# Moving three group norms and two weight rows of the output stage into the last key group of a hybrid attention layer

## The chip, the cores and the metric

One Trainium2 chip, all eight NeuronCores. Each core works on its own 256 of the 2048 tokens and on a copy of all keys and values that it computes itself, so no core waits for another. The time is device microseconds of the slowest core. The kernel before was timed in three runs; one more execution was profiled, and the trace used here is that of its slowest core, core 0.

## What is computed

```python
mod = silu(c) @ w_ada + b_ada               # six vectors: shift, scale, gate of mixer and FFN
h = rms_norm(x, g_norm_mix) * (1 + scale_a) + shift_a
qa, ka, va, qb, kb, vb, f_logit = split(h @ w_in)
ya = swa_sink_attention(qa, ka, va, sinks, slopes)              # 8 heads, window of 128
yb = forgetting_attention(qb, kb, vb, log_sigmoid(f_logit + b)) # 8 heads, causal over 2048
y = concatenate([rms_norm(ya, g_grp_a), rms_norm(yb, g_grp_b)])
x = x + gate_a * (y @ w_out)
h = rms_norm(x, g_norm_ffn) * (1 + scale_f) + shift_f
g, u = split(h @ w_gate_up)
x = x + gate_f * ((silu(g) * u) @ w_down)
return rms_norm(x, g_final)
```

Everything is float32. x is 2048 x 1024, y has 2 x 512 columns, the FFN is 2816 wide. A "y group" below is one of the two halves of y (`ya` or `yb`, 512 columns) for one of a core's two token tiles of 128: four groups in all.

## The kernel before

**Exact products from split operands.** A float32 product is made from two parts of each operand: a high part (a ScalarE copy into the rounded type) and a low part (the difference, made by VectorE or GpSimd). `split_product` (lines 83 to 87) issues three matmuls: high x high, high x low, low x high. So each weight that TensorE reads has first been loaded by SP's DMA queue, copied by ScalarE and subtracted by VectorE (GpSimd in the first stage).

**Two stages with a barrier.** `stage_mix` (line 309) computes both attentions up to the unnormalized y in SBUF; `nc.all_engine_barrier()` (line 1729) follows; `stage_output` (line 1290) does norms, w_out, residual and FFN.

**The order in stage_mix** is written out by class `Plan`: a list of items by tick. Each tick has at most one dense product job, and every engine walks through the same list (`plan.items`) and does its own part of each item, in the list's order. The last key group (g = 3) has base tick 60: value jobs at ticks 60 to 63 and 68 to 71, key jobs at 64 to 67 and 72 to 75. Its four attention units (one pair of heads each, token tile 0 only) start at ticks 69, 71, 75 and 77. A unit is a chain: scores (TensorE, L767), logits and minimum (VectorE, L1105, L1125), exp (ScalarE, L956), transposes (TensorE, L782), high part (ScalarE, L945), low part (VectorE, L1244), products with v (TensorE, L802), sum (VectorE, L1138), combine (TensorE, L811), and the update of y (VectorE, L1177 to L1194). Token tile 1 of y is complete after key group 1, and `ya` after the first units; only `yb` of tile 0 needs the last key group. Within a tick the order is: eviction of the job before, sums and outputs, transposes, scores, the job, products, combine, splits, logits, exp, and then what `extra` lists. Three PSUM banks (`acc`, NACC = 3) are handed out in rotation to all jobs in the list's order; a job waits until the third job before it was read (`bank_of`, L646). GpSimd makes the low parts of w_in (L611) and adds the causal mask to a unit's bias rows (item "mk", L641); SP's last DMA of the stage loads rows 0 to 2 of w_out (row t: input features 128t to 128t + 127) into `raw0` (L600).

**stage_output** treats all its weights as panels of up to 128 x 3072: three of w_out (rows 0 to 2, 3 to 5, 6 and 7), then gate and up panels of 384 FFN columns in turn, then w_down. A panel is loaded into one of three raw buffers, copied by ScalarE (`split`, L1520 to L1525), and subtracted by VectorE (L1610 to L1615); SP loads panel n when the low part of panel n - 3 is made (L1386). At the stage's start ScalarE and VectorE make the squares of the four y groups (L1529, L1618), a root and a reciprocal, and VectorE scales all four (L1624). TensorE transposes y (L1408), ScalarE and VectorE split the transposes into `t_hi`, `t_lo` with the group's gains (L1538, L1631), and TensorE multiplies with w_out, first for token tile 0, then for tile 1 (L1439 to L1444); the transposes of the new x of tile 0 come in front of the last panel of tile 1. The queue of VectorE is, in this order:

```python
for n in range(NM):                          # NM = 3 panels of w_out
    split(n + 1)
    for e in range(min(TX, n * GROUPS), min(TX, (n + 1) * GROUPS)):
        low_y(e)
split(NM + 2)                                # low parts of the first gate and up panel
...
dve.wait_ge(x_in, 16)
residual(0, gate_row[0], S_["mix"], S_["mixed"], S_["x1"])
```

The residual of a token tile (L1646, L1648) is followed by the norm on ScalarE (L1548, L1552), the scaling of x (L1671), TensorE's transposes (L1408), scaling and shift (L1656), high part (L1544) and low part (L1663) of the FFN's input. The first four FFN products are gate and up of tile 0, then gate and up of tile 1.

Of the kernel before, what the change touches and what calls it, by code (L numbers as in the profile page):

```python
# [6 lines left out]
F32 = mybir.dt.float32  # L7
# [5 lines left out]
P = 128  # L13
# [76 lines left out]
class Ahead:  # L90


    def __init__(self, k, stack):
        self.raw0 = k.sbuf("o_raw0", [P, DT * FW], F32, stack)
        self.raw_in = k.sem("o_raw_in0")
# [11 lines left out]
class Plan:  # L107
# [4 lines left out]
    def __init__(self):  # L112
# [138 lines left out]

        out = []
        for k in range(NT):
# [6 lines left out]
            out += [("rt", at_[k]) for at_ in [self.rt_at] if k in at_]  # L260
            out += [("T", q) for q in t_at.get(k, [])]
# [14 lines left out]
        for item in out:  # L276
# [7 lines left out]
            elif item[0] == "rt":  # L284
                self.acc.append(("rt", item[1]))
# [9 lines left out]
        for item in out:  # L295
# [7 lines left out]
            elif open_k and item[0] in ("C", "G", "rt"):  # L303
# [5 lines left out]
def stage_mix(k, d, y, gate_row, ahead, base):  # L309
# [64 lines left out]
    rden = at("at_inv", [P, NU, 2])  # L374
    assert top[0] <= 229368, top[0]


    with ExitStack() as st:
# [9 lines left out]
            "f_act logit_ready zero_set g_ready nf_ready nf_saved mask_in masked late_acc gate_bias_in")  # L388
# [109 lines left out]
    with nc.Block() as block:  # L498
        @block.sync
        def _(sp):  # L500
# [66 lines left out]
            for item in plan.items:  # L567
# [26 lines left out]
                elif item[0] == "gate_bias":  # L594
                    sp.wait_ge(E["h_lo_slow"], 2 * (plan.NH - plan.FAST))
                    for vec in (2, 5):
# [4 lines left out]
                         d["w_out"].rearrange("o (t p) n -> p (o t) n", p=P)[:, 0:KG, :]).then_inc(ahead.raw_in, 16)  # L601

        @block.gpsimd
        def _(pool):
# [11 lines left out]
            for item in plan.items:  # L616
# [11 lines left out]
                elif item[0] == "hl":  # L628
# [6 lines left out]
                    last.then_inc(E["h_lo_slow"], 1)  # L635
                elif item[0] == "mk":
# [8 lines left out]
        def _(pe):  # L645
# [208 lines left out]
        def _(act):  # L854
# [53 lines left out]
            for item in plan.items:  # L908
                if item[0] == "sq":
                    square(item[1])  # L910
                elif item[0] == "rs":
                    root(item[1])
                elif item[0] == "w":
# [52 lines left out]
                elif item[0] == "fa":  # L966
# [7 lines left out]
                    nc.scalar.activation(lsoft[:, :, :], lsoft[:, :, :], ACT.Ln, bias=1.0).then_inc(E["f_act"], 1)  # L974

        @block.vector
        def _(dve):
# [163 lines left out]
            def output(u):  # L1141
# [48 lines left out]
                if last_group:  # L1190
                    dve.wait_ge(E["job_free"], n + 1)
                    for hd in range(2):
                        part = y[:, s, col[hd]:col[hd] + HD]
                        nc.vector.tensor_scalar(part, part, inv[:, hd:hd + 1], None, ALU.mult)  # L1194
# [18 lines left out]
            for item in plan.items:  # L1213
# [9 lines left out]
                elif item[0] == "nw":  # L1223
                    newton(item[1])
                elif item[0] == "ev":
# [64 lines left out]
def stage_output(k, d, y, gate_row, ahead):  # L1290
# [22 lines left out]
    with ExitStack() as st:  # L1313
        raw = [ahead.raw0] + [k.sbuf(f"o_raw{s}", [P, DT * FW], F32, st) for s in range(1, NRAW)]
        split_slot = lambda s: [k.sbuf(f"o_{part}{s}", [P, DT * FW], F32R, st) for part in ("hi", "lo")]
        slots = [split_slot(s) for s in range(NSPLIT - 1)]
        t_hi, t_lo = k.sbuf("in_t_hi", [P, DT, OWN], F32R, st), k.sbuf("in_t_lo", [P, DT, OWN], F32R, st)
# [499 lines left out]
```

## Time and profile before

| | us |
|---|---|
| three runs, sorted | 694.64, 705.95, 708.97 |
| median | 705.95 |
| profiled execution | 697.65 |
| its span on the slowest core, core 0 | 695.8 |
| spans of the eight cores | 678.5 to 695.8 |

The span runs from the first to the last instruction of the core; the 1.85 us beyond it lie around it. Durations below come from the profiled execution. PE is TensorE, PEld its weight loads, DVE VectorE, ACT ScalarE, POOL GpSimd, SPq the queue of DMA issues of SyncE. L85 is line 85 of the kernel before.

### The profile page before, as it was taken

To read this page: it belongs to the slowest core of one execution; us is meant where nothing else is said; L and a number is where in the kernel's file an instruction comes from. 1 tells how busy PE (TensorE), PEld (TensorE's weight loads), DVE (VectorE), ACT (ScalarE), POOL (GpSimd) and SP (SyncE) were. 2 spreads that over 40 slices of the span, in tenths; PEclk is the share of its full clock that TensorE was granted. 3 is DMA by queue.
4 is the path that set the end of the run, shared out by engine and by line. 5 is a ranking of instruction groups with operands and counts; after the bars stand their busy time and mean duration, and the time that the engine had idled before them with its cause. 6 is when DMAs were issued, how large, how long until landed. Compare 5 with 4: busy or idle time off the path is not lost. (4 is left out here: it accounts for less than half of the span.)

```text
span 695.8 us, 10083 instructions; the slowest of 8 cores (678.5 to 695.8 us)
## 1 busy us (share of the span) xinstructions
PE 594.5 (85%) x3717; PEld 537.9 (77%) x3717; DVE 412.9 (59%) x829; ACT 321.4 (46%) x593; POOL 223.8 (32%) x169
## 2 busy tenths in 40 slices
PE   2458866897998999999989979567899999999995
PEld 1358856787897897988978868455899999997884
DVE  0883579743783479675865554785555555357324
ACT  4037565683772556646543231463244444364321
POOL 3006145147983866757382732000000000000000
PEclk9659887998998999999999989769899999999999
DMA  8988944719497376615355670099135553467301
GB/s 246 329 252 268 313 147 130 234 49 317 146 285 221 85 267 211 231 44 200 99 174 182 186 254 1 2 323 310 61 99 183 181 195 120 139 236 246 146 1 60
DMA packets 46694, 124.79 MB, mean 179 GB/s; under 512 B 3710, under 2 KB 23606, under 8 KB 45494
## 3 DMA queue, kind: packets, MB, share of 16 engines
q1 hardware_dynamic: 46646, 124.15, 55.7%
q8 instruction: 30, 0.49, 0.3%
q14 instruction: 18, 0.15, 0.1%
HBM read 123.02 MB, written 1.11 MB: 178 GB/s over the span
## 5 line engine op out<-in xcount | busy, mean ns | idle before, releaser
L611 POOL TENSOR_TENSOR w_lo<-w_raw,w_hi 128x512 fp32r<-128x512 f32 (+1 forms) x84 | 118.1, 1433 | 183.8 <-ACT w_hi L877 183.8
L1614 DVE TENSOR_TENSOR o_lo<-o_raw,o_hi 128x3072 fp32r<-128x3072 f32 (+2 forms) x24 | 74.1, 3089 | 42.7 <-ACT o_hi L1524 42.7
L85 PE MATMUL p_acc<-h_halves,w_hi 128*128 128x256 f32 (+1 forms) x232 | 83.5, 360 | 10.3 <-DVE v_b L1239 7.2
L85 PE MATMUL p_acc<-w_hi,h_halves 128*128 128x264 f32 (+2 forms) x272 | 82.6, 304 | 9.0 <-DVE q_b L1236 5.2
L85 PE MATMUL o_bank<-o_hi,in_t_hi 128*128 128x384 f32 (+1 forms) x256 | 84.9, 331 | 3.0 <-DVE in_t_lo L1663 3.0
L86 PE MATMUL o_bank<-o_lo,in_t_hi 128*128 128x384 f32 (+1 forms) x256 | 83.1, 325 | 0.0
L87 PE MATMUL o_bank<-o_hi,in_t_lo 128*128 128x384 f32 (+1 forms) x256 | 83.1, 324 | 0.0
L86 PE MATMUL p_acc<-w_lo,h_halves 128*128 128x264 f32 (+2 forms) x272 | 79.4, 292 | 0.0
L86 PE MATMUL p_acc<-h_halves,w_hi 128*128 128x256 f32 (+1 forms) x232 | 79.1, 341 | 0.0
L87 PE MATMUL p_acc<-w_hi,h_halves 128*128 128x264 f32 (+2 forms) x272 | 79.1, 291 | 0.0
L87 PE MATMUL p_acc<-h_halves,w_lo 128*128 128x256 f32 (+1 forms) x232 | 78.9, 340 | 0.0
L1524 ACT ACTIVATE o_hi<-o_raw 128x3072 fp32r<-128x3072 f32 (+2 forms) x24 | 61.2, 2557 | 30.4 <-PE o_bank L87 22.6
L85 PEld LDWEIGHTS p_acc<-w_hi,h_halves 128*128 128x128 f32 x272 | 53.9, 198 | 15.3 <-DVE q_b L1236 5.5
L945 ACT ACTIVATE pt<-p_tp 128x512 fp32r<-128x512 f32 x56 | 33.4, 597 | 62.1 <-PE p_tp L782 62.1
L85 PEld LDWEIGHTS p_acc<-h_halves,w_hi 128*128 128x128 f32 x232 | 46.7, 201 | 18.8 <-DVE v_b L1239 8.0
L1105 DVE CUSTOM_DVE_ANT_0 prob<-p_sc,bias 128x512 f32<-128x512 f32 (+1 forms) x64 | 37.2, 619 | 38.7 <-POOL bias L641 33.3
L86 PEld LDWEIGHTS p_acc<-w_lo,h_halves 128*128 128x128 f32 x272 | 54.0, 199 | 0.0
L87 PEld LDWEIGHTS p_acc<-w_hi,h_halves 128*128 128x128 f32 x272 | 53.9, 198 | 0.0
L85 PEld LDWEIGHTS o_bank<-o_hi,in_t_hi 128*128 128x128 f32 x256 | 48.8, 190 | 3.2 <-issue 3.2
L956 ACT ACTIVATE prob<-prob,at_max_neg 128x512 f32<-128x512 f32 (+1 forms) x64 | 42.1, 660 | 17.9 <-DVE at_max_neg L1125 13.5
L87 PEld LDWEIGHTS p_acc<-h_halves,w_lo 128*128 128x128 f32 x232 | 46.3, 199 | 4.7
L86 PEld LDWEIGHTS p_acc<-h_halves,w_hi 128*128 128x128 f32 x232 | 46.7, 201 | 3.4
(185 smaller groups left out, 1300.2 us busy)
## 6 DMA issues: line engine op xcount, KB each, us to landing
o_raw<-in_w_gate_up SPq DMA_DIRECT2D x12, 1536.0 KB, 8.2
w_raw<-in_w_pan SPq DMA_DIRECT2D x34, 512.0 KB, 5.8
tokens<-in_w_ada SPq DMA_DIRECT2D x32, 512.0 KB, 7.1
bias<-nf_rows SPq DMA_DIRECT2D x24, 512.0 KB, 7.9
o_raw<-in_w_down SPq DMA_DIRECT2D x7, 1536.0 KB, 6.8
x_half<-in_x_half SPq DMA_DIRECT2D x9, 1024.0 KB, 7.4
ada<-in_w_ada SPq DMA_DIRECT2D x16, 512.0 KB, 14.6
tokens<-in_x_tok SPq DMA_DIRECT2D x16, 512.0 KB, 10.7
```

Of the source, the lines that this page charges most:

```text
L85: nc.tensor.matmul(out, a_hi, b_hi, start=first, stop=False)
L86: nc.tensor.matmul(out, a_hi, b_lo, start=False, stop=False)
L87: return nc.tensor.matmul(out, a_lo, b_hi, start=False, stop=last)
L611: last = nc.gpsimd.tensor_tensor(w_lo[:, slot, rows, 0:w], raw_part(n)[:, rows, :], f32(w_hi[:, slot, rows, 0:w]), ALU.subtract)
L945: nc.scalar.activation(pt[q % 2][:, :, 0, :], tp[q % 2][:, :].rearrange("p (j q) -> p j q", q=P), ACT.Copy)\
L956: nc.scalar.activation(prob[u % 2][:, hd, 0:w], prob[u % 2][:, hd, 0:w], ACT.Exp, bias=m_neg[:, u, hd:hd + 1], scale=-1.0, accum_out=dn[:, ...
L1105: last = nc.vector.tensor_tensor_reduce(out=prob[u % 2][:, hd, 0:w], in0=sc[hd][:, 0:w], in1=bias[u % 3][:, hd, 0:w], scale=1.0, scalar=-4 ...
L1524: nc.scalar.activation(parts(n)[0], part(raw[n % NRAW], n), ACT.Copy).then_inc(w_hi_ready, 1)
L1614: nc.vector.tensor_sub(lo, whole, hi).then_inc(w_lo, 1)
```

## The change

In the last key group (ticks counted from its base, 60):

- y groups 2 and 3 (tile 1) and 0 (`ya` of tile 0) are squared by ScalarE at tick 61 (item "yq"); the root is formed from logarithm and exponential (tick 62, "yr") with a Newton step on VectorE (tick 63, "yw"). At ticks 73, 74, 75 VectorE scales a group ("ys"); at ticks 74, 75, 76 TensorE transposes it into a bank of the rotation, ScalarE makes the high parts and VectorE the low parts ("yt").
- Rows 0 and 1 of w_out are split at ticks 75 and 76 ("wo"): high part by ScalarE, low part by GpSimd. SP's queue gets one more DMA at its end, rows 3 to 5 of w_out into `raw1`, behind a wait for the last of the rows of w_ada.
- ScalarE loads the table for the square root at the end of the stage.

In the output stage:

- Only group 1 (`yb` of tile 0) is left to be normed, transposed and split. TensorE starts with rows 0 and 1 of w_out for both tiles, then transposes group 1, and takes the other rows: row 2 for both tiles, rows 3 to 7 for tile 0, rows 3 to 5 and half of 6 and 7 for tile 1, the transposes of x of tile 0, and the other half.
- The low parts of the first gate and up panel (`BY_POOL`) are made by GpSimd; VectorE goes from the last panel of w_out to the residual of tile 0. ScalarE makes the high part of the up panel behind the norm of tile 0.
- SBUF addresses of the output stage are written by hand, and panels are waited for through `low_done` (VectorE's count or GpSimd's).

The core of the diff:

```diff
@@ Plan @@
+        self.EARLY_Y = [2, 3, 0]
+        self.yt_at = {base[3] + 14 + i: i for i in range(3)}
+        for i in range(3):
+            extra[base[3] + 1].append(("yq", i))
+            extra[base[3] + 13 + i].append(("ys", i))
+        extra[base[3] + 2].append(("yr",))
+        extra[base[3] + 3].append(("yw",))
+        for r in range(2):
+            extra[base[3] + 15 + r].append(("wo", r))
...
+            out += [("yt", at_[k]) for at_ in [self.yt_at] if k in at_]
             out += [("T", q) for q in t_at.get(k, [])]
             out += [("S", u) for u in range(self.NU) if at[u] == k]
@@ stage_mix: SyncE, GpSimd, TensorE @@
+            sp.wait_ge(E["late_acc"], DT * len(plan.LATE))
+            sp.dma_start(ahead.raw1[:, 0:KG * D].rearrange("p (t c) -> p t c", c=D),
+                         d["w_out"].rearrange("o (t p) n -> p (o t) n", p=P)[:, KG:2 * KG, :]).then_inc(ahead.raw1_in, 16)
...
+                elif item[0] == "wo":
+                    r = item[1]
+                    pool.wait_ge(E["wo_hi"], r + 1)
+                    nc.gpsimd.tensor_tensor(ahead.wo_lo[r][:, :], ahead.raw0[:, r * D:(r + 1) * D], f32(ahead.wo_hi[r][:, :]), ALU.subtract)
...
+                elif item[0] == "yt":
+                    i = item[1]
+                    slot, rows = y_rows(i)
+                    bank = bank_of(A["yt", i])
+                    pe.wait_ge(E["y_scaled"], i + 1)
+                    for q, t in enumerate(rows):
+                        last = nc.tensor.transpose(bank[:, q * P:(q + 1) * P], y[:, slot, t * P:(t + 1) * P], k.ident[:, :])
+                    last.then_inc(E["job_done"], 1)
@@ stage_mix: ScalarE @@
+                elif item[0] == "yq":
...
+                    nc.scalar.activation(ahead.y_sq[:, i, :], group_y(i), ACT.Square,
+                                         accum_out=y_ss[:, i:i + 1]).then_inc(E["y_sq"], 1)
+                elif item[0] == "yr":
...
+                elif item[0] == "yt":
...
+                    act.wait_ge(E["job_done"], n + 1)
+                    for q, t in enumerate(rows):
+                        last = nc.scalar.activation(ahead.t_hi[:, t, slot * P:(slot + 1) * P], acc[n % NACC][:, q * P:(q + 1) * P],
+                                                    ACT.Copy, scale=k.cols[:, V_GGRP + t:V_GGRP + t + 1])
+                    last.then_inc(E["yt_hi"], 1)
+                elif item[0] == "wo":
...
+                    nc.scalar.activation(ahead.wo_hi[r][:, :], ahead.raw0[:, r * D:(r + 1) * D], ACT.Copy).then_inc(E["wo_hi"], 1)
@@ stage_mix: VectorE @@
+                elif item[0] == "ys":
+                    i = item[1]
+                    dve.wait_ge(E["y_inv"], 1)
+                    nc.vector.tensor_scalar(group_y(i), group_y(i), y_rstd[:, i:i + 1], None, ALU.mult).then_inc(E["y_scaled"], 1)
+                elif item[0] == "yt":
...
+                    dve.wait_ge(E["yt_hi"], i + 1)
+                    for q, t in enumerate(rows):
+                        cols = slice(slot * P, (slot + 1) * P)
+                        last = nc.vector.scalar_tensor_tensor(ahead.t_lo[:, t, cols], acc[n % NACC][:, q * P:(q + 1) * P],
...
+                    last.then_inc(E["job_free"], 1)
@@ stage_output: SyncE, TensorE @@
-                for n in range(1, NP):
+                for n in range(2, NP):
...
-                        sp.wait_ge(w_lo, n - NRAW + 1)
+                        low_done(sp, n - NRAW)
...
+                for i in (1, 0):
+                    mixed_rows(i, range(0, READY))
+                pe.wait_ge(S_["y_scaled"], 1)
+                group_transposes(0, y)
+                for i in (1, 0):
+                    mixed_rows(i, range(READY, KG))
+                mixed_rows(0, range(KG, 2 * KG))
+                mixed_rows(0, range(2 * KG, DT))
+                mixed_rows(1, range(KG, 2 * KG))
+                mixed_rows(1, range(2 * KG, DT), [0])
+                x_transposes(0)
+                mixed_rows(1, range(2 * KG, DT), [1])
@@ stage_output: ScalarE @@
+                split(1)
+                act.wait_ge(S_["y_sq_dve"], 1)
+                nc.scalar.activation(root[:, 0:1], ssq[:, 0:1], ACT.Sqrt, bias=k.eps[:, 0:1], scale=1.0 / WA).then_inc(S_["y_root"], 1)
+                split(2)
+                high_y(0)
+                split(NM + 1)
                 for i in range(NT):
                     norm(i)
-                    if i:
+                    if i == 0:
+                        split(NM + 2)
+                    else:
                         nc.scalar.preload_act_table_set("silu_and_others")
                         silu(0, 0)
@@ stage_output: GpSimd, VectorE @@
+            @block.gpsimd
+            def _(pool):
+                for n in BY_POOL:
+                    pool.wait_ge(w_hi_ready, n + 1)
+                    whole, hi, lo = to_split(n)
+                    nc.gpsimd.tensor_tensor(lo, whole, f32(hi), ALU.subtract).then_inc(w_lo_pool, 1)
...
-                for n in range(NM):
-                    split(n + 1)
-                    for e in range(min(TX, n * GROUPS), min(TX, (n + 1) * GROUPS)):
-                        low_y(e)
-                split(NM + 2)
+                split(2)
+                low_y(0)
+                split(NM)
```

with `BY_POOL = (NM, NM + 1)` and `READY = 2`.

## Rows read from the trace of the kernel before

**Rows 1.** The page's chain of waits: share of the span by engine.
```profile
PE 27%; DVE 4%; ACT 2%; DMA 2%; issue 1%
```

**Rows 2.** Busy time by stretches: the columns name engines; then granted clock, DMA share, GB/s.
```profile
436.00:449.40 13.40, 8.67 (x50) 6.80 (x49) 10.00 (x34) 4.20 (x12) 0.00 (x0) 0.80 0.00 0
...
505.40:550.00 44.60, 44.60 (x252) 44.41 (x253) 22.10 (x17) 20.17 (x17) 0.00 (x0) 0.96 0.43 142
```

**Rows 3.** VectorE in order of time, the seam and the output stage's start.
```profile
448.83 0.42 DVE L1194 TENSOR_SCALAR y<-y,at_inv 128x64 f32<-128x64 f32 x2
449.93 0.70 DVE L1618 CUSTOM_DVE_ANT_0 o_bank<-y 128x512 f32<-128x512 f32 x1 [0.68 <-PEq L1729]
...
453.06 1.68 DVE L1624 TENSOR_SCALAR y<-y,o_inv 128x512 f32<-128x512 f32 x4
...
458.77 2.15 DVE L1631 SCALAR_TENSOR_TENSOR in_t_lo<-o_tp,cols,in_t_hi 128x128 fp32r<-128x128 f32 x8
...
478.46 3.36 DVE L1614 TENSOR_TENSOR o_lo<-o_raw,o_hi 128x3072 fp32r<-128x3072 f32 x1 [2.65 <-ACT o_hi L1524]
481.74 0.69 DVE L1646 TENSOR_TENSOR o_bank<-o_bank,gate_row 128x512 f32<-128x512 f32 x1
...
483.79 0.69 DVE L1648 TENSOR_TENSOR x<-o_bank,x 128x512 f32<-128x512 f32 x1
```

**Rows 4.** ScalarE in order of time, output stage.
```profile
455.37 2.15 ACT L1538 ACTIVATE in_t_hi<-o_tp,cols 128x128 fp32r<-128x128 f32 x8
...
469.65 2.77 ACT L1524 ACTIVATE o_hi<-o_raw 128x3072 fp32r<-128x3072 f32 x1 [4.56 <-DMA o_raw<-in_w_gate_up]
475.66 2.77 ACT L1524 ACTIVATE o_hi<-o_raw 128x3072 fp32r<-128x3072 f32 x1 [3.23 <-DMA o_raw<-in_w_gate_up]
```

**Rows 5.** TensorE in order of time, output stage.
```profile
461.76 0.78 PE L85 MATMUL o_bank<-wo_hi,in_t_hi 128*128 128x512 f32 x1
...
481.79 0.39 PE L86 MATMUL o_bank<-wo_lo,in_t_hi 128*128 128x512 f32 x1
482.02 0.39 PE L87 MATMUL o_bank<-wo_hi,in_t_lo 128*128 128x512 f32 x1
487.03 1.97 PE L1408 MATMUL o_tp<-ident,y 128*128 128x128 f32 x8 [4.63 <-DVE y L1671]
...
501.36 1.04 PE L1408 MATMUL o_tp<-ident,y 128*128 128x128 f32 x8
505.39 0.50 PE L85 MATMUL o_bank<-o_hi,in_t_hi 128*128 128x384 f32 x1 [2.99 <-DVE in_t_lo L1663]
```

**Rows 6.** ScalarE in order of time, last key group.
```profile
367.50 0.38 ACT L938 ACTIVATE v_b<-p_acc 128x256 fp32r<-128x256 f32 x1 [4.99 <-PE p_acc L87]
...
414.15 1.04 ACT L877 ACTIVATE w_hi<-w_raw 128x1024 fp32r<-128x1024 f32 x1
...
434.59 0.71 ACT L956 ACTIVATE prob<-prob,at_max_neg 128x512 f32<-128x512 f32 x1
```

**Rows 7.** VectorE in order of time, last key group.
```profile
429.92 0.42 DVE L1239 TENSOR_TENSOR k_b<-p_acc,k_b 128x256 fp32r<-128x256 f32 x1 [1.64 <-ACT k_b L938]
...
431.78 0.69 DVE L1105 CUSTOM_DVE_ANT_0 prob<-p_sc,bias 128x512 f32<-128x512 f32 x1
...
437.57 0.69 DVE L1244 TENSOR_TENSOR pt<-p_tp,pt 128x512 fp32r<-128x512 f32 x1
```

**Rows 8.** GpSimd in order of time, first stage.
```profile
181.91 7.09 POOL L611 TENSOR_TENSOR w_lo<-w_raw,w_hi 128x512 fp32r<-128x512 f32 x4
...
417.74 4.99 POOL L641 TENSOR_TENSOR bias<-bias,mask 128x512 f32<-128x512 f32 x4
```

**Rows 9.** SyncE's queue of DMA issues, output stage.
```profile
458.88 23.33 SPq L1388 DMA_DIRECT2D o_raw<-in_w_gate_up  x5
```

**Rows 10.** VectorE in order of time, first stage.
```profile
181.96 2.33 DVE L1266 SCALAR_TENSOR_TENSOR late_sum<-tokens,c_act,late_sum 128x1024 f32<-128x1024 f32 x1
...
413.00 1.28 DVE L1266 SCALAR_TENSOR_TENSOR late_sum<-tokens,c_act,late_sum 128x1024 f32<-128x1024 f32 x1
```

More of the change, by code:

```diff
@@ L374, in stage_mix, with y_rows @@
     rden = at("at_inv", [P, NU, 2])
+    y_ss, y_var, y_rstd, y_rt, y_neg_half, y_more_half = (at("y_" + n, [P, 4]) for n in ("sum", "var", "rstd", "tmp", "neg_half", "more_half"))
+    group_y = lambda i: y[:, plan.EARLY_Y[i] // 2, plan.EARLY_Y[i] % 2 * WA:(plan.EARLY_Y[i] % 2 + 1) * WA]
+    def y_rows(i):
+        n = plan.EARLY_Y[i]
+        return n // 2, range(n % 2 * (DT // 2), (n % 2 + 1) * (DT // 2))
     assert top[0] <= 229368, top[0]
@@ L1193, in output @@
                         part = y[:, s, col[hd]:col[hd] + HD]
[L1194 removed]
+                        last = nc.vector.tensor_scalar(part, part, inv[:, hd:hd + 1], None, ALU.mult)
+                    last.then_inc(E["y_done"], 1)
             def forget(g):
@@ L1435, in _ @@
-                for e in range(TX):
-                    pe.wait_ge(S_["y_scaled"], 2 * (group(e)[0] + 1))
-                    group_transposes(e, y)
-                for i in range(NT):
-                    for n, (t0, nt) in enumerate(mix_rows):
-                        if i == NT - 1 and n == NM - 1:
-                            x_transposes(0)
-                        pe.wait_ge(S_["t_lo"], i * GROUPS + (t0 + nt - 1) // QT + 1)
-                        row_products(n, i, t_hi, t_lo, S_["mix"], DT)
+                            last = split_product(nc, bank[2 * i + half][:, :], act_hi[:, t, i * P:(i + 1) * P],
+                                                 act_lo[:, t, i * P:(i + 1) * P], hi[:, j, cols], lo[:, j, cols],
+                                                 t == 0, t == FT - 1)
@@ new lines, in row_products, with mixed_rows @@
+                        if t0 + nt == FT:
+                            last.then_inc(S_["down"], 1)
+                    return last
+                def mixed_rows(i, rows, halves=range(2)):
+                    for half in halves:
+                        cols = slice(half * HW, (half + 1) * HW)
+                        for t in rows:
+                            if t >= READY:
+                                low_done(pe, t // KG)
+                            if i == 0 and t >= DT // 2:
+                                pe.wait_ge(S_["t_lo"], 1)
+                            hi, lo = wo_row(t)
+                            last = split_product(nc, bank[2 * i + half][:, :], t_hi[:, t, i * P:(i + 1) * P],
+                                                 t_lo[:, t, i * P:(i + 1) * P], hi[:, cols], lo[:, cols], t == 0, t == DT - 1)
+                        if rows.stop == DT:
+                            last.then_inc(S_["mix"], 1)
```

178 lines of the change are left out of this document (110 added, 68 removed).

## The prediction

> **What bounds the kernel now.** I read the chain of waits first, then the busy time by stretches, then the order of time engine by engine around the seam between the two stages. The chain is mostly TensorE, the other engines together have a third of its share [rows 1], and from 505.4 us TensorE is busy without a gap [rows 2]. So a gain must come from the part in which TensorE waits, and what is won before 505.39 is kept to the end: behind it the two kernels do the same work in the same order. The seam has two such parts. In the last 13.4 us of the first stage TensorE works 8.67 us, half-empty because the last two attention units run as a chain through all engines [rows 2]. Then the output stage: its first product starts 12.5 us after the last VectorE instruction of the first stage (448.83 + 0.42 = 449.25, to 461.76), and TensorE stands still again for 4.63 us before the transposes at 487.03 [rows 3, 5]. The reader is to see why in VectorE's rows: the residual of 481.74 reads banks whose products were done long before, but it stands in the queue behind the low part of an FFN panel at 478.46, which had waited 2.65 us for ScalarE, which had waited 3.23 us for the transfer [rows 3, 4]. Of the stretch from 449.25 to the restart at 505.39, 56.14 us, the change wants a part back.
>
> **The change, step by step: the first stage.** Three squares and six small steps on 128x3 come into ticks 61 to 63. ScalarE idles 4.99 us before 367.50, waiting for TensorE [rows 6], and three squares of 512 columns (about 0.6 us each, since a 512-column pass at 434.59 takes 0.71) fit there; the small ones put ScalarE back by about 1.3 us at a place where VectorE has idle time. I cost all of it at nothing; without the cover it is some 4 us.
> In ticks 73 to 76 each of the three groups costs VectorE a scaling (1.68 for four, 0.42), TensorE four transposes (1.04 for eight, 0.52), ScalarE four copies and VectorE four low parts (2.15 for eight, 1.08 each) [rows 3 to 5]; two rows of w_out cost ScalarE 1.04 each [rows 6] and GpSimd two times 1.25 each [rows 8]. All together, one behind the other: 3 x (0.42 + 0.52 + 1.08 + 1.08) + 2 x 1.04 = 11.4 us, GpSimd aside. That is the upper end; the lower end is TensorE's own 1.6.
> Walked through the queues: group 0 fits in front of 429.92, where VectorE idles 1.64 us [rows 7], and costs TensorE's order 0.5. Group 1's transposes cost 0.5 more, and its four low parts stand on VectorE in front of the logits of the third unit: their start goes from 431.78 to about 433.55 [rows 7]. The third scaling comes only behind those logits, at about 435.9; so group 2 is transposed at 436.4, copied by ScalarE until 438.0, and the exp of the third unit, which stood at 434.59, waits behind it in ScalarE's queue. Behind the exp comes the second row of w_out, 1.04, and only then, at 440.7, the first high part of that unit, so VectorE's low part of 437.57 comes at 441.3 [rows 6, 7]. From there on everything is one chain to 449.25, so the first stage ends **3.75 us later**, at 453.0. I take this value, not an end, because it follows the queues.
> Other queues: GpSimd's mask addition for the fourth unit, done by 422.73 before [rows 8], now stands behind the first w_out row (from 433.5), so it ends at about 438.5; its reader comes at 441.9, so it costs nothing with 3.4 us to spare. SP's second w_out transfer is the last of its stage, and nothing is behind it. ScalarE's table load moves into the wait before the barrier.
>
> **The output stage**, counted from the end of the first stage (barrier 0.68 as before [rows 3]). TensorE starts at 0.7 with 24 products of the two ready rows. Products of 512 columns start 0.23 apart at the upper clock level, 2.4 GHz (24 in 5.5 us, 12 in 2.7); TensorE comes out of a stretch granted 0.80, and the first products of the old stage took twice as long (0.78 against 0.39, the level of 1.2 GHz) [rows 2, 5], so I add 1.8 for the first eight: 24 in 7.3 us. Then four transposes (8.5), row 2 (11.2), rows 3 to 5 of token tile 0 (15.3) and rows 6, 7 (18.1). The low parts they need are there: row 2 at 4.1, rows 3 to 5 at 8.1 (loaded already in the first stage; 2.77 high, 3.36 low), the last y group at 10.7, rows 6, 7 at about 14 [rows 3, 4]. So the 11 us in which TensorE waited for the first transposed group and its weights go.
> The residual of tile 0 is no longer behind an FFN panel: it ends at 19.4. From the residual's end to TensorE's transposes the old kernel took 2.55 us (484.48 to 487.03), so x is ready at 22.0, and TensorE, busy with tile 1 until 23.6, does not wait. From transposes to the next product it took 4.03 (501.36 to 505.39) [rows 3, 5]: the first gate product starts at 27.6 and ends at 31.8 (24 products of 384 columns at three quarters of 0.23).
> What is late next is GpSimd. It makes the low parts of the first gate and up panel, 128x3072 each, which cost VectorE 3.36. The nearest row is the mask additions with nothing beside them, four of 512 columns in 4.99: 7.5 us a panel. The other end is 7.09 for four: 10.6 [rows 8]. I take 7.5. The gate panel's transfer is issued at 4.1 and lands 10.8 later, as before (458.88 to 469.65): 14.9; the up panel 6.0 after it (475.66) [rows 4, 9]. ScalarE makes the high part until 17.7, GpSimd the low part until 25.2; up: high part after the norm, 23.7, low part until **32.8**. The up product waits 1.0 for it, ends at 37.0, and the restart of 505.39 comes 4.03 later, at **41.0**.
> GpSimd's slower row has a cause in the trace: while it took 7.09, VectorE ran additions with two SBUF tensors, and these took 2.33 in place of 1.28 [rows 8, 10]. In the 15 us that count here, VectorE's instructions have a PSUM operand (residual, scaling of h, low part of h), save one short scaling of x.
> The Trainium skill, "GPSIMD Engine Reference", sections 4.1 and 8, advises against just this: elementwise work belongs on VectorE, about twice as fast, and GpSimd shares its SBUF interfaces with VectorE, contended by VectorE instructions with two SBUF inputs or in a two-port mode. The trace agrees (3.36 against 7.5; 2.33 against 1.28). By my rows the move holds the up product back by 1.0 us; if the contention that the rule names reached these two instructions, the time would be that of rival (a).
>
> **The sum.** 56.14 - 41.0 = 15.1 won, 3.75 given back: 11.4 us. The profiled execution took 697.65 (span 695.8, 1.85 around it), so **686.3 us**, 1.6% less. The median of the runs shown, 705.95, lies 8.3 above that execution, the fastest, 694.64, 3.0 below.
>
> **Rivals.**
> (a) *GpSimd at its slow row*, 10.6 a panel. For it: the residuals and the scaling of x do touch SBUF. Against: no two-SBUF additions. Low parts at 28.3 and 38.9, restart at 47.1, gain 9.0 - 3.75 = 5.3: 692.4 us.
> (b) *The insertions don't overlap in the first stage.* For it: they sit in the half-empty tail where each step waits for another engine, and each of the three groups is a round trip. 11.4 instead of 3.75: 694.0 us.
> (c) *They overlap wholly*, TensorE's 1.6 alone. Against: the second w_out row stands in ScalarE's queue in front of the chain. 684.2 us.
> (d) *Slower: GpSimd becomes the bound of the output stage.* Place: the up product behind two low parts in a row. The whole gain is gone when the second low part ends at 44.2, that is at 13.2 a panel, 2.2 us for 512 columns against 1.25 and 1.77 [rows 8]. The trace has no single GpSimd instruction of 3072 columns; at twice the quiet rate, 15.0 a panel, it ends at 47.7, restart 55.9, total 701.2 us.
> (e) *The residual is in front in VectorE's queue, but its norm is not in ScalarE's*: it stands behind the gate panel's high part, which waits for the transfer. It bites when the panel lands after 16.6 (now 14.9); landing at 21, both panels and the restart come 6.1 later: 692.4 us.
>
> **How the numbers follow.** Forecast 0.50, (a) 0.14, (b) 0.16, (c) 0.12, (d) 0.05, (e) 0.03. The forecast's own range is 683 to 690. The whole range, 679 to 699, takes in (a), (b), (c) and (e), and on either side some 5 us of spread, as the runs shown have it; it leaves out (d) and little else. About 2% is what a measurement of this kernel can tell from no change. From 697.65 that needs 683.7, which half of (c) and the edge of the forecast reach (0.12); against the median of 705.95 it needs 691.8, which the forecast itself reaches, and I give that reading 0.18 more: faster 0.30. Slower by 2% needs more than (d) as I price it: 0.03. The rest, 0.67, is within.
>
> **What would show it.** Right: first-stage VectorE ends 3 to 5 us later; the third unit's exp stands behind four ScalarE copies; TensorE's first product starts under 1 us after the barrier and the transposes of x have no idle time before them; the first residual starts about 17 us after the seam, not 32; GpSimd's two instructions take about 7.5 us each, and the up product waits for the second. Wrong: GpSimd over 10 us; a seam more than 7 us later; a gap in front of the x transposes; or new idle time behind the restart, which I count as unchanged.

## The result, and the profile after

The changed kernel took 686.92 us (median of 4 runs, 685.98 to 690.42), the kernel before on the same chip 700.3 (median of 4, 694.55 to 708.97); ratio 0.9895 with a 95% interval of 0.9867 to 0.9924. A few executions of either kernel take some per cent longer than the rest (here 705.95 and 708.97 of the kernel before): the medians count them, the ratios leave them out. A second series (a9_changed_again below) gave 0.9864 [0.9834, 0.9894]. So the change wins 1.0 to 1.4%: faster, by less than 2%. The profiled execution took 686.8 us (span 685.0 on the slowest core, core 4) against 697.65, so 10.85 us between the two profiles.

The time is followed here by four marks: **t0**, the start of VectorE's last addition to the rows of `gate_row` in the first stage, ahead of all inserted transposes and w_out rows of the changed kernel; **t1**, the end of VectorE's last instruction of the first stage; the first FFN product; and **t2**, the restart of TensorE at the gate product of token tile 1 (505.39 before). The lines shown are those of the slowest core of each execution, which is not always the same core. Mark t0 in the trace of before, VectorE in order of time (start, duration, what it is, then idle time before it and its releaser):

```profile
421.68 1.48 DVE L1283 TENSOR_TENSOR gate_row<-p_acc,gate_row 128x512 f32<-128x512 f32 x2 [6.47 <-PE p_acc L832]
```

The changed kernel's VectorE, same view, from t0 to the second FFN tile:

```profile
421.27 1.48 DVE L1388 TENSOR_TENSOR gate_row<-p_acc,gate_row 128x512 f32<-128x512 f32 x2 [6.37 <-PE p_acc L867]
...
433.02 0.68 DVE L1184 CUSTOM_DVE_ANT_0 prob<-p_sc,bias 128x512 f32<-128x512 f32 x1
...
439.97 0.42 DVE L1273 TENSOR_SCALAR y<-y,at_inv 128x64 f32<-128x64 f32 x2
...
452.11 0.42 DVE L1273 TENSOR_SCALAR y<-y,at_inv 128x64 f32<-128x64 f32 x2
...
469.53 0.70 DVE L1773 TENSOR_TENSOR o_bank<-o_bank,gate_row 128x512 f32<-128x512 f32 x1 [3.00 <-PE o_bank L87]
...
474.03 3.97 DVE L1798 TENSOR_SCALAR y<-x,o_inv 128x1024 f32<-128x1024 f32 x1
...
487.16 0.75 DVE L1798 TENSOR_SCALAR y<-x,o_inv 128x1024 f32<-128x1024 f32 x1
```

The reader is to see two things. The residual (469.53) now waits for TensorE's products and for nothing else; it used to stand behind two low parts of FFN panels at 481.74 [rows 3]. And one instruction, the scaling of x, took 3.97 us for tile 0 and 0.75 for tile 1, with the same shape. TensorE of the changed kernel shows what that cost:

```profile
453.19 0.77 PE L85 MATMUL o_bank<-wo_hi,in_t_hi 128*128 128x512 f32 x1 [1.70 <-PEq L1856]
...
460.62 0.60 PE L1522 MATMUL o_tp<-ident,y 128*128 128x128 f32 x4
...
478.06 1.09 PE L1522 MATMUL o_tp<-ident,y 128*128 128x128 f32 x8 [1.84 <-DVE y L1798]
482.13 0.42 PE L85 MATMUL o_bank<-o_hi,in_t_hi 128*128 128x384 f32 x1 [1.60 <-DVE in_t_lo L1790]
...
494.59 0.49 PE L85 MATMUL o_bank<-o_hi,in_t_hi 128*128 128x384 f32 x1 [2.99 <-DVE in_t_lo L1790]
```

The first product starts 0.66 after t1 (452.53), where it took 12.5 before; the transposes of x still wait, 1.84 where it was 4.63 [rows 5], and the releaser named is the scaling of x. The up product has no idle time of its own. GpSimd of the changed kernel:

```profile
432.96 2.40 POOL L670 TENSOR_TENSOR wo_lo<-o_raw,wo_hi 128x1024 fp32r<-128x1024 f32 x1 [13.02 <-ACT wo_hi L990]
435.32 2.79 POOL L676 TENSOR_TENSOR bias<-bias,mask 128x512 f32<-128x512 f32 x2
440.22 2.39 POOL L670 TENSOR_TENSOR wo_lo<-o_raw,wo_hi 128x1024 fp32r<-128x1024 f32 x1 [2.12 <-ACT wo_hi L990]
470.64 6.80 POOL L1734 TENSOR_TENSOR o_lo<-o_raw,o_hi 128x3072 fp32r<-128x3072 f32 x1 [28.04 <-ACT o_hi L1651]
```

The first FFN low part runs from 470.64 to 477.44; the scaling of x begins inside it and ends 0.56 behind its end, at 478.00. ScalarE of the changed kernel, with the insertions of the first stage and then the FFN panels:

```profile
436.56 1.14 ACT L979 ACTIVATE in_t_hi<-p_acc,cols 128x128 fp32r<-128x128 f32 x4 [1.39 <-PE p_acc L881]
437.57 0.74 ACT L1034 ACTIVATE prob<-prob,at_max_neg 128x512 f32<-128x512 f32 x1
...
439.08 1.06 ACT L990 ACTIVATE wo_hi<-o_raw 128x1024 fp32r<-128x1024 f32 x1
440.02 1.20 ACT L1023 ACTIVATE pt<-p_tp 128x512 fp32r<-128x512 f32 x2
...
467.79 2.77 ACT L1651 ACTIVATE o_hi<-o_raw 128x3072 fp32r<-128x3072 f32 x1 [3.59 <-DMA o_raw<-in_w_gate_up]
```

And the changed kernel's busy time by stretches, the last 13.4 us of the first stage and the stretch from the restart on (columns as in [rows 2]):

```profile
439.10:452.50 13.40, 7.99 (x43) 6.26 (x42) 9.98 (x34) 6.21 (x13) 2.39 (x1) 0.79 0.00 0
494.60:540.00 45.40, 45.40 (x256) 45.20 (x257) 22.51 (x18) 20.18 (x17) 0.00 (x0) 0.96 0.44 144
```

Behind the restart TensorE has no gap, as before [rows 2], and from t2 to the end of the span it is 190.4 us in both kernels. Between the slowest cores of the two profiles, then:

| us | before | after | difference | predicted |
|---|---|---|---|---|
| t0 | 421.68 | 421.27 | -0.41 | 0 |
| t0 to t1 | 27.57 | 31.26 | +3.69 | +3.75 |
| t1 to first FFN product | 43.76 | 29.60 | -14.16 | 27.6 (after) |
| t1 to t2 | 56.14 | 42.06 | -14.08 | -15.1 |
| t2 | 505.39 | 494.59 | -10.80 | -11.4 |

The same marks on all eight cores of the two profiles say less. Core 0 of the kernel before, from which everything so far was read, has the longest stretch from t1 to t2 of its eight (51.67 to 56.14, mean 54.0); in the changed kernel it is 39.59 to 43.06, mean 41.3. From t0 to t1 the mean goes from 26.8 to 30.9. So in the means the output stage wins 12.7 us, the first stage gives back 4.1, and from t0 to t2 it is 8.6 us (80.8 to 72.3), not 10.4.

### The profile page after: what moved, and what is told of

Read it like the earlier page. It is cut to its first block and busy times, and to the rows that moved or that the text cites. A ratio compares the mean times of both kernels' runs of the same rounds, so it can differ in the third digit from the quotient of the medians.

```text
span 685.0 us, 10105 instructions; the slowest of 8 cores (673.1 to 685.0 us)
## 1 busy us (share of the span) xinstructions
PE 595.2 (87%) x3717; PEld 537.7 (78%) x3717; DVE 403.6 (59%) x831; ACT 322.6 (47%) x602; POOL 242.5 (35%) x173
## 5 line engine op out<-in xcount | busy, mean ns | idle before, releaser
L85 PE MATMUL p_acc<-h_halves,w_hi 128*128 128x256 f32 (+1 forms) x232 | 84.6, 365 | 8.3 <-DVE v_b L1344 5.0
L1745 DVE TENSOR_TENSOR o_lo<-o_raw,o_hi 128x3072 fp32r<-128x3072 f32 (+2 forms) x22 | 67.4, 3064 | 36.1 <-ACT o_hi L1651 36.1
L86 PE MATMUL p_acc<-h_halves,w_hi 128*128 128x256 f32 (+1 forms) x232 | 80.5, 347 | 0.0
L85 PEld LDWEIGHTS p_acc<-h_halves,w_hi 128*128 128x128 f32 x232 | 48.0, 207 | 17.2 <-DVE v_b L1344 5.4
L86 PEld LDWEIGHTS p_acc<-h_halves,w_hi 128*128 128x128 f32 x232 | 47.9, 206 | 3.4
```

The source lines that it names most:

```text
L85: nc.tensor.matmul(out, a_hi, b_hi, start=first, stop=False)
L86: nc.tensor.matmul(out, a_hi, b_lo, start=False, stop=False)
L1745: nc.vector.tensor_sub(lo, whole, f32(hi)).then_inc(w_lo, 1)
```

## The experiments

The theory after this reading: the first stage's 3.7 us are the queue positions of the insertions; the seam's missing 1.06 us are the scaling of x, held by GpSimd. Rivals: GpSimd is slow or late itself, the gain comes from one part alone, and the hold is an accident of one execution. Ratios are to the kernel before in the same series: its median was 698.87 us beside e1 to e4, 697.68 beside e5 to e8, and 698.3 beside the last two.

**The changed kernel again (a9_changed_again)**, no edit.

> The changed kernel as it is, beside the kernel before on one chip. Theory (the seam won 13.4 us, the first stage gave back 3.7, and behind the restart nothing differs): about 7 to 10 us shorter than before, ratio 0.986 to 0.990, and the scaling of x again takes 3 to 5 us (it is held by GpSimd's low part). Rival (the hold was an accident of one profiled execution): the scaling takes under 1 us and TensorE does not wait before the transposes of x.

689.68 us, ratio 0.9864 [0.9834, 0.9894]. VectorE and then GpSimd in its trace:

```profile
472.95 3.93 DVE L1798 TENSOR_SCALAR y<-x,o_inv 128x1024 f32<-128x1024 f32 x1
```
```profile
469.50 6.83 POOL L1734 TENSOR_TENSOR o_lo<-o_raw,o_hi 128x3072 fp32r<-128x3072 f32 x1 [26.96 <-ACT o_hi L1651]
```

It is no accident: the scaling took 3.93 and ended 0.55 behind GpSimd's instruction (476.33 to 476.88). TensorE waited 1.80 for it. From t0 to t1 it took 30.35. On the eight cores of the first profile of the changed kernel the scaling took 1.37 to 4.93; TensorE waited 1.84 to 2.80 for it on cores 0, 2, 4 and 7, 0.82 on core 3, and not at all on cores 1, 5 and 6.

**GpSimd's low parts in pieces (e1_pool_pieces)**: eight instructions of 384 columns instead of one of 3072.

```diff
-                    nc.gpsimd.tensor_tensor(lo, whole, f32(hi), ALU.subtract).then_inc(w_lo_pool, 1)
+                    for t in range(DT):
+                        last = nc.gpsimd.tensor_tensor(lo[:, t, :], whole[:, t, :], f32(hi[:, t, :]), ALU.subtract)
+                    last.then_inc(w_lo_pool, 1)
```

> GpSimd's two low parts of 128x3072 in eight instructions of 384 columns each. In the changed kernel VectorE's scaling of x for tile 0 took 3.97 us in place of 0.75 while GpSimd's first long instruction ran. Theory 1 (the scaling is held until the GpSimd instruction that is running ends): a piece lasts about 0.9 us, so the scaling takes at most 0.75 + 0.9 = 1.7 us, TensorE's 1.84 us of idle time before the transposes of x goes, and the first gate product starts 1.8 us earlier. GpSimd then needs 0.5 us more a panel and the up product waits for it, so the restart is only 0.5 to 1 us earlier: about 686 us. Theory 2 (the two share a port at a rate, however long an instruction is): the scaling stays near 4 us and nothing moves. Rival 3 (overhead of each instruction on GpSimd dominates): the two panels take over 20 us in place of 14 and the kernel is 3 us or more slower.

691.14 us, ratio 0.9909 [0.9875, 0.9944]. Its GpSimd, VectorE and TensorE:

```profile
471.04 16.41 POOL L1735 TENSOR_TENSOR o_lo<-o_raw,o_hi 128x384 fp32r<-128x384 f32 x16 [27.89 <-ACT o_hi L1651]
```
```profile
473.61 0.95 DVE L1800 TENSOR_SCALAR y<-x,o_inv 128x1024 f32<-128x1024 f32 x1
```
```profile
475.64 1.04 PE L1522 MATMUL o_tp<-ident,y 128*128 128x128 f32 x8
479.66 0.41 PE L85 MATMUL o_bank<-o_hi,in_t_hi 128*128 128x384 f32 x1 [1.59 <-DVE in_t_lo L1792]
...
487.50 0.69 PE L85 MATMUL o_bank<-o_hi,in_t_hi 128*128 128x384 f32 x1 [3.44 <-POOL o_lo L1735]
```

The mechanism held: with short GpSimd instructions the scaling takes 0.95, the transposes of x have no idle time, and the first FFN product comes 27.5 after t1, where the prediction had put it (27.6). The size was wrong: sixteen short instructions took 16.41 against 13.99 for the two long ones, so the second low part ended 35.3 after t1 and the up product waited 3.44 for it. The restart came 45.1 after t1, 3.1 later than in the changed kernel; the intervals of the totals overlap. Rival (d)'s place is real: cure the hold this way and GpSimd is the next bound.

**The scaling of x on ScalarE (e2_scale_by_scalar)**: the same scaling, taken from VectorE's queue.

```diff
+                    act.wait_ge(S_["x_inv"], i + 1)
+                    nc.scalar.activation(xn[:, i, :], x1[:, i, :], ACT.Copy, scale=inv[:, i:i + 1]).then_inc(S_["xn"], 1)
...
-                    dve.wait_ge(S_["x_inv"], i + 1)
-                    nc.vector.tensor_scalar(xn[:, i, :], x1[:, i, :], inv[:, i:i + 1], None, ALU.mult).then_inc(S_["xn"], 1)
```

> The scaling of x by the inverse root is made by ScalarE (1.06 us for 1024 columns) in place of VectorE; GpSimd's instructions stay whole. If the hold of VectorE's scaling is the whole cause of TensorE's 1.84 us wait before the transposes of x, that wait goes, the first gate product starts about 1.8 us earlier, GpSimd's second low part ends as before or 0.3 later, and the restart is about 1.5 us earlier: about 685.5 us. If something else (the norm, the transfer) would be late anyway, the transposes start where they did.

688.34 us, ratio 0.9874 [0.9805, 0.9944]. TensorE:

```profile
478.36 1.03 PE L1522 MATMUL o_tp<-ident,y 128*128 128x128 f32 x8
482.38 0.41 PE L85 MATMUL o_bank<-o_hi,in_t_hi 128*128 128x384 f32 x1 [1.61 <-DVE in_t_lo L1792]
487.06 0.44 PE L85 MATMUL o_bank<-o_hi,in_t_hi 128*128 128x384 f32 x1 [0.28 <-POOL o_lo L1736]
...
495.37 0.41 PE L85 MATMUL o_bank<-o_hi,in_t_hi 128*128 128x384 f32 x1 [2.99 <-DVE in_t_lo L1792]
```

In this trace t1 is at 455.26 (t0 at 423.54), so the transposes come 23.1 after t1, without idle time in front of them, and the restart 40.1 after it: 1.95 earlier than in the changed kernel (in the means over eight cores 40.5 against 41.3, since there only some cores wait long for the scaling). GpSimd's two instructions took 6.85 and 6.78. In the total the interval is too wide to tell it from the changed kernel.

**The residual behind the low parts again (e3_vector_lows)**: part one of the change alone. `BY_POOL` is empty, and VectorE makes both FFN low parts in front of the residual, as before.

```diff
-        BY_POOL = (NM, NM + 1)
+        BY_POOL = ()
...
-                split(NM)
+                split(NM + 2)
```

> Undoes the second part alone: VectorE makes the low parts of the first gate and up panel in front of the residual, as before; the first part (groups and rows in the key group) stays. Theory: the residual waits for the up panel's transfer again; restart 6.5 us later than in the changed kernel, about 693.4 us, which is 4.3 us under the profiled execution of before. Rival (the second part brings nothing, since TensorE would wait for GpSimd anyway): within 1.5 us of the changed kernel.

696.73 us, ratio 0.9986 [0.9965, 1.0007]. VectorE, then TensorE:

```profile
475.08 3.36 DVE L1736 TENSOR_TENSOR o_lo<-o_raw,o_hi 128x3072 fp32r<-128x3072 f32 x1 [4.67 <-ACT o_hi L1651]
481.30 3.36 DVE L1736 TENSOR_TENSOR o_lo<-o_raw,o_hi 128x3072 fp32r<-128x3072 f32 x1 [2.86 <-ACT o_hi L1651]
484.57 0.69 DVE L1764 TENSOR_TENSOR o_bank<-o_bank,gate_row 128x512 f32<-128x512 f32 x1
```
```profile
489.87 0.48 PE L1522 MATMUL o_tp<-ident,y 128*128 128x128 f32 x1 [9.78 <-DVE y L1789]
...
506.99 0.41 PE L85 MATMUL o_bank<-o_hi,in_t_hi 128*128 128x384 f32 x1 [2.99 <-DVE in_t_lo L1781]
```

The early norms, transposes and weight rows by themselves win nothing that can be measured. TensorE starts its products almost 12 us earlier in the stage (0.66 after t1 for 12.5) and then stands still for 9.78 us in front of the transposes of x, because the residual still waits for the transfers of two FFN panels. From t0 (425.07) to t2 (506.99) it took 81.9 against 83.7 before: 1.8 won, where I had expected 4.3, since the panels' transfers, not the products, set the restart.

**The kernel before with GpSimd's low parts alone (e4_before_gpsimd_lows)**: part two of the change alone, in the kernel before.

```diff
+        BY_POOL = (NM, NM + 1)
...
+            @block.gpsimd
+            def _(pool):
+                for n in BY_POOL:
+                    pool.wait_ge(w_hi_ready, n + 1)
+                    lo, whole, hi = low_part(n)
+                    nc.gpsimd.tensor_tensor(lo, whole, hi, ALU.subtract).then_inc(w_lo_pool, 1)
...
-                split(NM + 2)
```

> The kernel before with the second part alone: GpSimd makes the low parts of the first gate and up panel, the residual of tile 0 comes in front; nothing moves into the key group. Theory: the first stage ends where it did, the first residual starts about 25 us after the seam in place of 32.5, the restart comes 6.6 us earlier: about 691 us. Together with the 4.3 us of the first part alone that makes the 10.8 measured, so the two parts add. Rival (the two overlap: either alone brings most of it): 688 us or less.

693.25 us, ratio 0.9924 [0.9903, 0.9945]. VectorE, GpSimd and TensorE:

```profile
474.58 0.70 DVE L1662 TENSOR_TENSOR o_bank<-o_bank,gate_row 128x512 f32<-128x512 f32 x1 [4.32 <-PE o_bank L87]
...
479.08 1.80 DVE L1687 TENSOR_SCALAR y<-x,o_inv 128x1024 f32<-128x1024 f32 x1
```
```profile
473.51 6.83 POOL L1620 TENSOR_TENSOR o_lo<-o_raw,o_hi 128x3072 fp32r<-128x3072 f32 x1 [47.17 <-ACT o_hi L1531]
```
```profile
500.31 0.66 PE L85 MATMUL o_bank<-o_hi,in_t_hi 128*128 128x384 f32 x1 [2.99 <-DVE in_t_lo L1679]
```

The residual waits for the products here, 23.5 after t1 (451.06), and the restart, at 500.31, is 49.25 after t1 instead of 56.14. From t0 (424.20) to t2 it took 76.1: 7.6 won. With e3's 1.8 that makes 9.4 of the 10.4 that the whole change wins between these marks on the slowest cores, as if the parts added. The means over eight cores don't bear that out: from t0 to t2 they are 80.8 before, 79.5 in e3, 76.3 in e4 and 72.3 in the changed kernel. Alone the parts win 1.4 and 4.5, together 8.6: the larger one is the residual's place, and 2.7 us come only with both. The scaling of x came late into GpSimd's instruction, took only 1.80, and ended again 0.54 behind it (480.34 to 480.88).

**The y groups seven to nine ticks earlier (e5_groups_early)**, the w_out rows left where they are.

```diff
-        self.yt_at = {base[3] + 14 + i: i for i in range(3)}
+        self.yt_at = {base[3] + n: i for i, n in enumerate((6, 8, 9))}
...
-            extra[base[3] + 13 + i].append(("ys", i))
+            extra[base[3] + (4, 6, 7)[i]].append(("ys", i))
```

> The three groups are scaled at ticks 64, 66, 67 and transposed and split at ticks 66, 68, 69 of the last key group; the two w_out rows stay at ticks 75 and 76. The mark of comparison is the time from VectorE's first addition to gate_row (tick 73) to the end of its last instruction of the first stage: 27.6 us in the kernel before, 31.3 in the changed one. Theory (the third group's scaling stands behind the third unit's logits and its copies in front of that unit's exp): with the groups gone from there the time falls to about 27.9; the second w_out row alone costs 0.3. TensorE has 4.5 us of idle time behind tick 70, so the 1.4 us of transposes cost nothing there. Total about 3 us less than the changed kernel. Rival (the second w_out row, 1.04 us in front of the chain, is most of it): about 30. Rival (the work costs the same wherever it stands, since TensorE is the bound at ticks 64 to 69): the mark comes up to 3.5 us later and the total stays.

691.3 us, ratio 0.9888 [0.9819, 0.9958], and 30.95 from t0 to t1: the expected 27.9 did not come. The trace shows why. VectorE and GpSimd:

```profile
434.69 3.15 DVE L1273 TENSOR_SCALAR y<-y,at_inv 128x64 f32<-128x64 f32 x2
...
442.36 2.50 DVE L1273 TENSOR_SCALAR y<-y,at_inv 128x64 f32<-128x64 f32 x2
...
453.11 0.42 DVE L1273 TENSOR_SCALAR y<-y,at_inv 128x64 f32<-128x64 f32 x2
```
```profile
434.15 2.40 POOL L670 TENSOR_TENSOR wo_lo<-o_raw,wo_hi 128x1024 fp32r<-128x1024 f32 x1 [6.36 <-ACT wo_hi L990]
436.51 2.51 POOL L676 TENSOR_TENSOR bias<-bias,mask 128x512 f32<-128x512 f32 x2
442.28 2.36 POOL L670 TENSOR_TENSOR wo_lo<-o_raw,wo_hi 128x1024 fp32r<-128x1024 f32 x1 [3.26 <-ACT wo_hi L990]
```

Two tiny scalings of y, 0.42 us together when nothing runs on GpSimd, took 3.15 and 2.50: they fell into GpSimd's w_out rows, the first pair also into the mask addition behind the row. In the changed kernel the same pair, at 439.97, started just ahead of GpSimd's row of 440.22 and took 0.42. So the rows must move as well.

**The w_out rows alone three and four ticks earlier (e7_rows_early)**, the groups left where they are.

```diff
-            extra[base[3] + 15 + r].append(("wo", r))
+            extra[base[3] + (12, 12)[r]].append(("wo", r))
```

> The two w_out rows alone are split at tick 72, behind the last panel of w_in; the groups stay at ticks 73 to 76. Theory: from the gate_row mark to the end of the stage 30.4 to 31.0 us in place of 31.3, since VectorE's queue (update of y, low parts of the third group) is the limit behind ScalarE's row. Rival (ScalarE's row in front of the chain costs its whole 1.04 and GpSimd's mask addition behind a row costs more): 29.5 or less.

689.84 us, ratio 0.9878 [0.9832, 0.9925], and 30.79 from t0 to t1, as expected. ScalarE:

```profile
439.29 1.14 ACT L979 ACTIVATE in_t_hi<-p_acc,cols 128x128 fp32r<-128x128 f32 x4 [1.39 <-PE p_acc L881]
440.30 0.73 ACT L1034 ACTIVATE prob<-prob,at_max_neg 128x512 f32<-128x512 f32 x1
```

The exp of the third unit still stands behind the four copies of the last group. The scaling of x took 4.91 here.

**Both (e6_groups_rows_early)**: the two edits above together.

> Both moves together. Theory: the tail of the first stage is that of the kernel before, 27.6 us from the gate_row mark to the end, and the total falls by 3.5 us against the changed kernel. If the tail is 27.6 and the total does not fall, the work was paid for between ticks 64 and 72.

686.33 us, ratio 0.9828 [0.9785, 0.9871], and 27.83 from t0 (424.04) to t1 against 27.57 before any insertion. VectorE:

```profile
433.81 1.63 DVE L1273 TENSOR_SCALAR y<-y,at_inv 128x64 f32<-128x64 f32 x2
...
451.45 0.42 DVE L1273 TENSOR_SCALAR y<-y,at_inv 128x64 f32<-128x64 f32 x2
```

Moved work now lies ahead of t0; it shows no cost there (from ScalarE's forget-gate step of tick 64 to t0 it is 40.3 us, 41.5 in the changed kernel and 41.9 before). Either move alone leaves the first stage 3.2 to 3.4 us long, both together give all but 0.3 back (0.9 in the means over eight cores, 27.65 against 26.78). Part of the rest may be the pair of scalings at 433.81: it stands inside GpSimd's mask additions (430.36 to 435.39) and took 1.63 in place of 0.42.

**Both, and the scaling on ScalarE (e8_early_and_scalar, and again as e9_best_again)**: e6 and e2 together.

> Both moves of the first stage, and the scaling of x by ScalarE in place of VectorE. Theory: the two gains add, 3.5 and 1.5 us against the changed kernel: about 682 us on the chip of the first comparison, a ratio of 0.982 to the kernel before. Rival (ready rows in w_out earlier only move TensorE's waiting to GpSimd's low part of the up panel): no faster than the better of the two alone.

> Groups 3 to 10 ticks earlier, both weight rows at tick 72, scaling of x on ScalarE. Theory: the two repairs add, 3.5 us of the first stage and 1 to 2 us of the seam, so about 5 us below the changed kernel of this call and ratio to before 0.978 to 0.983. Rival (what one repair wins, another wait takes back): within 2 us of the changed kernel.

e8: 684.18 us, ratio 0.9788 [0.9735, 0.9841]. e9, beside a9 and in more runs: 685.1 us, ratio 0.9800 [0.9773, 0.9826], 4.6 us below the changed kernel's median of that series, with intervals that don't touch. TensorE of e9:

```profile
473.01 1.04 PE L1522 MATMUL o_tp<-ident,y 128*128 128x128 f32 x8
477.04 0.41 PE L85 MATMUL o_bank<-o_hi,in_t_hi 128*128 128x384 f32 x1 [1.62 <-DVE in_t_lo L1792]
481.73 0.45 PE L85 MATMUL o_bank<-o_hi,in_t_hi 128*128 128x384 f32 x1 [0.26 <-POOL o_lo L1736]
...
490.05 0.66 PE L85 MATMUL o_bank<-o_hi,in_t_hi 128*128 128x384 f32 x1 [2.99 <-DVE in_t_lo L1792]
```

Against a9's marks it wins 2.8 us from t0 to t1 (27.53 against 30.35) and 0.5 from t1 to t2 (41.34 against 41.88); in the means over eight cores it is 3.1 (27.8 against 30.9) and nothing (41.0 both). So the first repair is worth nearly all of its price, and the second less than the 1.95 of e2: the transposes of x wait no more, but the up product now waits for GpSimd (0.26 here, 1.30 in e8). The 4.6 us of the medians are 1.2 more than the 3.4 between the marks, and the two profiled executions differ by only 2.2 (685.67 and 683.46); that is not explained by these traces.

## Why the prediction was right, and where it was not

**The sum was right in its mechanism, with one term left out and its start read on one core.** 686.3 us was predicted and 686.92 measured. But the gain was counted from a profiled execution: as a ratio it says 0.984 (686.3 to 697.65), which between the two profiles came out as 0.984 (10.85 us won of the 11.4 forecast) and in the repeated runs as 0.9895 and 0.9864. Those ratios take 7 to 9.5 us off. One reason seems to lie in the first term, 56.14: it is the longest of the eight cores' stretches, whose mean is 54.0, while the forecast end of the stretch, 41.0, is close to the mean of the changed kernel, 41.3. So the mechanism and its marks held, the gain was counted some 2 us too large, and the close agreement of the absolute time is in part luck: the profiled execution lay 3 us above the two shorter runs of that series (694.55 and 694.64).

**The first stage, +3.75.** Measured +3.69, and for the reason given: the logits of the third unit came at 433.02 (433.55 predicted), its exp, at 437.57, stands directly behind four copies of the last group (438.0 predicted; 434.59 before [rows 6]), then comes the second w_out row in front of the unit's high part. Rivals (b), 11.4, and (c), 1.6, are out. In the means over eight cores the five profiled kernels with the late insertions (the changed one twice, e1, e2, e3) took 30.9 to 31.0 from t0 to t1, the two without them (before, e4) 26.8 and 26.7, so the term stands at 4.1 to 4.3. What the prediction did not see: the pair of scalings at 439.97 escaped GpSimd's row at 440.22 by a hair; in e5 a pair that started 0.08 behind the row took 2.50.

**Squares and small steps, nothing.** The three squares ran at 362.38 to 364.3 in ScalarE's idle time, as costed; t0 did not come later (421.27 against 421.68). GpSimd's moved mask addition ended at 438.11 (438.5 predicted), 3.2 us ahead of its reader.

**Products of the ready rows, 7.3 us and the group transposes at 8.5.** They started 0.66 after t1 and the transposes at 460.62, 8.1 after it, so they took 7.4. The first product took 0.77, the time of the lower clock level, and the first nine stood about 0.43 apart, the others 0.23; the sum had eight. The residual came 17.0 after t1 (17 predicted), and the gate panel's transfer was waited for until 467.79, 15.3 after t1 (14.9), so its high part was done at 470.56, before the residual's end at 472.28. The norm does stand behind that high part in ScalarE's queue, as rival (e) has it, but the panel came before 16.6, so the rival did not bite.

**GpSimd, 7.5 us a panel.** 13.99 for two, 7.0 a panel; the second low part ended 32.1 after t1 (32.8). Rivals (a) and (d) are out at their prices. VectorE did cost GpSimd something, but little: with the scaling on ScalarE two panels in a row took 13.58 (e8). The changed kernel, then e8:

```profile
470.64 13.99 POOL L1734 TENSOR_TENSOR o_lo<-o_raw,o_hi 128x3072 fp32r<-128x3072 f32 x2 [28.04 <-ACT o_hi L1651]
```
```profile
468.26 13.58 POOL L1736 TENSOR_TENSOR o_lo<-o_raw,o_hi 128x3072 fp32r<-128x3072 f32 x2 [36.24 <-ACT o_hi L1651]
```

On the changed kernel's cores the first panel took 6.78 to 6.85, and the second 7.22 to 7.24 where it came straight behind the first and the held scaling (cores 0, 2, 4, 7), 6.78 to 6.79 where it came later (cores 1, 5, 6). So each engine waited for the other: VectorE's scaling of 0.75 up to 4.2 us for a running panel (4.93 on core 7), GpSimd about 0.4 for the scaling.

**The step that failed: "TensorE, busy with tile 1 until 23.6, does not wait".** I had found the one VectorE instruction without a PSUM operand, "save one short scaling of x", and given it no price, because the contention that the rows showed [rows 8, 10] was that of two-SBUF additions, 1.28 to 2.33. It took 3.97 instead of 0.75, the transposes of x were 1.84 late, the first FFN product came at 29.6 instead of 27.6, and the restart at 42.06 instead of 41.0 (the up product's wait of 1.0, which I had counted, disappeared behind it). A gap in front of the transposes of x stood among the signs of being wrong, and it came. I had looked for the cost of sharing on GpSimd's side; nearly all of it fell on VectorE's. That it is GpSimd's running instruction is shown three ways: pieces of 1.03 us cut it to 0.95 (e1); moving the scaling to ScalarE took the wait away (e2); and in six traces (the changed kernel twice, e4, e5, e6, e7), and on all eight cores of the first of them, the scaling began at different points of GpSimd's instruction and ended 0.54 to 0.56 behind its end. Where nothing ran on GpSimd (before, and e3) it took 0.75.

The Trainium skill, "SBUF — State Buffer", section "Who interferes with whom", states this: VectorE and GpSimd share a port pair by an exclusive lock, `tensor_scalar` may run in a mode that needs it, and whoever starts first keeps it for the whole instruction. The traces agree: 3.97, 3.93, 1.80 (e4), 3.82 (e5), 3.39 (e6) and 4.91 us (e7) for 0.75, and the 0.4 us that GpSimd waited in its turn. In the prediction I had weighed only the shorter rule of the Trainium skill, "GPSIMD Engine Reference", section 8, and drew from it a GpSimd slower by 3.1 us a panel (rival (a)); the runs show 0.4 us, once.

**What won the time.** The prediction gave one sum for both parts. Alone, the early groups and rows are worth 0.9986 [0.9965, 1.0007] and the residual's place 0.9924 [0.9903, 0.9945]. In the means from t0 to t2 the first wins 1.4 us alone and 4 beside the second: it pays mostly where the second has freed the residual from the FFN transfers. Which piece of the first part pays, the groups or the weight rows, no run separates.

## What to carry to other kernels

Before an instruction is moved to GpSimd, list every VectorE instruction that will start while it runs and that has no PSUM operand: each may wait until it ends, however short it is itself. Not every one does: the reciprocal of 128x1 at 473.83, just in front of the held scaling and inside the same GpSimd instruction, took its usual 0.16. So a long GpSimd instruction goes where VectorE has only PSUM work, or the short one goes to ScalarE. Work put into the half-empty end of a stage is not free because its engines idle; it costs what it puts in front of the chain in each queue, and moving it a few ticks ahead gave 3.4 us back here, but only when both inserted kinds were moved. Starting TensorE earlier wins little while a later step on the same path still waits for a transfer (1.4 us in e3). And a gain that is read on the slowest core of one execution is worth checking on the other cores of the same trace: here it was 10.4 us between the slowest cores and 8.6 in the means.

## What was not expected of the hardware

- A 128x1024 scaling of 0.75 us on VectorE took up to 4.91 us in the lines read here, and a pair of 128x64 scalings of 0.42 up to 3.15, beside GpSimd subtractions and mask additions; additions with a PSUM operand at the same time were not touched (the residual's four took 0.69 to 0.70 each from 469.53 to 472.28, across GpSimd's start at 470.64).
- On GpSimd eight subtractions of 384 columns cost 8.2 us where one of 3072 took 6.8: about 0.2 us for each further instruction ((16.41 - 13.58) / 14, with e8's two panels in a row).
